# First norm of a hybrid decoder layer: w_ada in fp32 on SyncE's queue, rows multiplied by VectorE

### Which function is being tuned?

```python
mod = silu(c) @ w_ada + b_ada                      # c (16, 1024), w_ada (1024, 6*1024)
shift1, scale1, gate1, shift2, scale2, gate2 = split(mod, 6)
h = rms_norm(x, norm1_g) * (1 + scale1) + shift1   # x (16, 2048, 1024) float32
x = x + gate1 * token_mixer(h, w_in, ...)          # w_in holds w_qk, w_v, w_z, w_xbc, w_dt
h = rms_norm(x, norm2_g) * (1 + scale2) + shift2
x = x + gate2 * conv_ffn(h, w_up, ..., w_down)
```

### Which lines change?

SyncE, not GpSimd, loads the two blocks of w_ada, in fp32, ahead of x; the products take fp32 operands. GpSimd keeps the statistics; VectorE multiplies the rows, the first two groups before it takes the modulation products out of PSUM, the third behind the evictions of the first group, the fourth behind those of the second. w_v and w_z are asked for after the third group's statistics instead of after the second group.

```diff
@@ -576,8 +576,7 @@
     r = Room(0)
     xts = r.ring("xt", 8, [128, 1024])
     xn_a = r.ring("xn", 8, [128, 1024])
-    wa = r.ring("wa", 2, [128, 8, 1024], BF16)
-    r = Room(YR + 40 * KB)
+    wa = r.ring("wa", 2, [128, 8, 1024])
     junk_a = r.one("junk", [128, 1024], BF16)
 
     r = Room(YR)
@@ -726,7 +725,7 @@
             e.wait_ge(*u.empty)
             for fc in range(8):
                 for k in range(8):
-                    i = e.mm(u.t[:, fc * NSEQ:(fc + 1) * NSEQ], wa[m][:, k, fc * 128:(fc + 1) * 128], sc_b[:, k, :],
+                    i = e.mm(u.t[:, fc * NSEQ:(fc + 1) * NSEQ], wa[m][:, k, fc * 128:(fc + 1) * 128], cT[:, k, :],
                              k == 0, k == 7)
             i.then_inc(*u.filled)
 
@@ -1295,6 +1294,8 @@
         e.ts(a_bc[:], a_bc[:], -1.0, None, ALU.mult).then_inc(*dve_prep.tick("a"))
         e.wait_ge(*act_prep.at("c"))
         e.copy(sc_b[:], cT[:]).then_inc(*dve_prep.tick("sc_b"))
+        dve_norm(e, 0, 0)
+        dve_norm(e, 0, 1)
         ob, _ = _PF["b_ada"]
         e.wait_ge(*d_const[0].at())
         for m in (1, 0):
@@ -1306,6 +1307,14 @@
                 dve_scale(e, scl1, 1, "g1")
         e.wait_ge(*PS.of("ada", 0).out)
         e.wait_ge(*dve_prep.at("s", 1))
+
+    def dve_norm(e, b, q4):
+        for i in range(4):
+            t = q4 * 4 + i
+            e.wait_ge(*rooted.at(b, 0, q4, i, 1))
+            if q4 > 1:
+                e.wait_ge(*PS.of("nt", b, 0, q4 - 2, 7).full)
+            e.ts(xn_a[t % 8][:], xts[t % 8][:], nstat[:, 2, t:t + 1], None, ALU.mult).then_inc(*xnormed.tick(b, 0, q4, i))
 
     def dve_scale(e, sx, mi, gname):
         og, _ = _PF[gname]
@@ -1591,8 +1600,6 @@
 
 
     def pool_ada(e, zero, big):
-        for m in (1, 0):
-            e.dma(wa[m][:], wada_d[m]).then_inc(*d_wa[m].tick())
         e.memset(ones_f[:], 1.0)
         e.memset(ones_b[:], 1.0)
         e.memset(mean_b[:], 1.0 / 128)
@@ -1615,17 +1622,13 @@
                 e.wait_ge(*PS.of("late", p - 2).full)
             e.dma(wap[p % 2][:], wada_d[m][:, :, half * 512:(half + 1) * 512]).then_inc(*d_wap[p % 2].tick(p))
 
-    def pool_norm(e, b, w, q4, src, xn):
+    def pool_norm(e, b, w, q4):
         for i in range(4):
             t = q4 * 4 + i
             e.wait_ge(*squared.at(b, w, q4, i))
             e.ts(nstat[:, 1, t:t + 1], nstat[:, 0, t:t + 1], 1.0 / D, EPS, ALU.mult, ALU.add).then_inc(*rooted.tick(b, w, q4, i, 0))
             e.wait_ge(*rooted.at(b, w, q4, i, 0))
             e.tt(nstat[:, 2, t:t + 1], nstat[:, 1, t:t + 1], mhalf[:, 0:1], ALU.pow).then_inc(*rooted.tick(b, w, q4, i, 1))
-            e.wait_ge(*rooted.at(b, w, q4, i, 1))
-            if q4 > 1:
-                e.wait_ge(*PS.of("nt", b, w, q4 - 2, 7).full)
-            e.ts(xn[t % 8][:], src(t), nstat[:, 2, t:t + 1], None, ALU.mult).then_inc(*xnormed.tick(b, w, q4, i))
 
     def pool_first_x(e, b):
         e.dma(wdt[:], wdt_d).then_inc(*d_wdt[0].tick(b))
@@ -1867,6 +1870,8 @@
     def sp_ada(e):
         for i, (t, src) in enumerate(((pfm[:], pfm_d), (pbc[:], pbc_d), (cT[:], cT_d))):
             e.dma(t, src).then_inc(*d_const[i].tick())
+        for m in (1, 0):
+            e.dma(wa[m][:], wada_d[m]).then_inc(*d_wa[m].tick())
 
     def sp_norm(e, b):
         for tt in range(16):
@@ -2102,6 +2107,8 @@
             if b == 0:
                 for q4 in range(4):
                     dve_turned(e, b, 0, q4, scl1, 0)
+                    if q4 < 2:
+                        dve_norm(e, b, q4 + 2)
             dve_ssd(e, b)
             dve_attn(e, b)
             dve_tail(e, b)
@@ -2117,8 +2124,8 @@
             if b == 0:
                 pool_first_x(e, b)
                 for q4 in range(4):
-                    pool_norm(e, b, 0, q4, lambda tt: xts[tt % 8][:], xn_a)
-                    if q4 == 1:
+                    pool_norm(e, b, 0, q4)
+                    if q4 == 2:
                         pool_first_vz(e, b)
             pool_ssd(e, b, minus)
             pool_attn(e, b, zero)
```

### Where does the old version spend its time?

One profiled execution on the slowest core, in us unless ns is written; L12 is line 12 of the kernel. 1 busy time (PEld: TensorE's weight loads), 2 busy tenths in 40 slices (PEclk: granted clock), 3 DMA queues, 4 the chain that ended last, 5 costly groups with the idle time before them and its releaser, 6 DMA issues.

```text
span 2644.4 us, 50147 instructions; the slowest of 8 cores (2625.4 to 2644.4 us)
## 1 busy us (share of the span) xinstructions
PE 2390.9 (90%) x14176; PEld 1244.4 (47%) x14440; DVE 1583.8 (60%) x3128; ACT 1495.5 (57%) x2966; POOL 1007.9 (38%) x1366
## 2 busy tenths in 40 slices
PE   2788888669989999999999899889997999999998
PEld 2534444335555554444454444445554554444444
DVE  1668774436663366557484799747775337474754
ACT  3566665548884354436272777679987336352432
POOL 4445555221114543335353355621111553333333
PEclk9899999879999999999999999999999999999999
DMA  9675657566423245536343222142212217353441
GB/s 215 132 147 109 131 105 152 164 154 108 109 74 120 65 139 171 155 102 193 97 134 112 73 58 76 42 141 66 66 50 96 105 49 229 93 158 98 125 128 48
DMA packets 115848, 303.37 MB, mean 115 GB/s; under 512 B 13584, under 2 KB 32336, under 8 KB 113728
## 3 DMA queue, kind: packets, MB, share of 16 engines
q1 hardware_dynamic: 98864, 253.95, 30.3%
q0 software_dynamic: 16720, 46.21, 11.9%
HBM read 308.23 MB, written 54.87 MB: 137 GB/s over the span
## 4 chain that ended last, share of the span: by engine, by line
PE 68%; DMA 9%; issue 7%; DVE 6%; ACT 6%; POOL 3%; SPq 1%; DVEq 0%; ACTq 0%; POOLq 0%; another core or an unknown queue 0%
PE ps L114 61%; PE ps L117 4%; PE ps L121 4%; DMA wof<-w_out 3%; DVE accv L139 2%; DMA xt<-x 2%; DMA wx<-scr_wx 2%; ACT agv L124 1%; DVE agv L139 1%; SPq L162 1%; POOL actT L127 1%; ACT junk L124 1%; ACT L124 1%; DMA wv<-w_v 1%; POOL wob L136 1%
## 5 line engine op out<-in xcount | busy, mean ns | idle before, releaser
L114 PE MATMUL ps<-hT,wup 128*128 128x512 bf16 x2759 | 612.6, 379 | 3.0
L139 DVE SCALAR_TENSOR_TENSOR agv<-ps,pfm_sb,agv 128x511 f32<-128x511 f32 x704 | 481.8, 743 | 53.7 <-ACT agv L124 38.9
L114 PEld LDWEIGHTS ps<-hT,wup 128*128 128x128 bf16 x2816 | 275.5, 98 | 327.8
L124 ACT ACTIVATE agv<-ps,pfm_sb 128x512 f32<-128x512 f32 x352 | 266.3, 777 | 259.9 <-POOL actT L127 166.0
L124 ACT ACTIVATE PT<-ps 128x512 bf16<-128x512 f32 (+3 forms) x640 | 318.8, 537 | 95.4 <-PE ps L114 78.7
L127 POOL TENSOR_TENSOR actT<-agv 128x512 bf16<-128x512 f32 x176 | 224.3, 1274 | 369.9 <-ACT agv L124 338.2
L114 PE MATMUL ps<-wdn,actT 128*128 128x512 bf16 x1377 | 307.2, 379 | 3.1 <-POOL actT L127 1.4
L127 DVE TENSOR_TENSOR tb<-ps,gate_bc 128x512 f32<-128x512 f32 x128 | 88.5, 691 | 336.7 <-PE ps L114 336.7
L127 POOL TENSOR_TENSOR x<-x,tb 128x512 f32<-128x512 f32 x128 | 162.7, 1271 | 328.4 <-DVE tb L127 306.6
L117 PE MATMUL ps<-vtok,PT 128*128 128x129 bf16 x2176 | 233.7, 225 | 55.2 <-POOL PT L158 42.5
L114 PE MATMUL ps<-hT,wqk 128*128 128x512 bf16 x999 | 263.2, 392 | 12.3 <-DVE kT L139 5.0
(11 more groups left out here) (181 smaller groups left out, 3608.2 us busy)
## 6 DMA issues: line engine op xcount, KB each, us to landing
wup<-scr_wup SPq DMA_DIRECT2D x176, 512.0 KB, 3.7
mk<-scr_mask SPq DMA_DIRECT2D x96, 256.0 KB, 3.9
x<-x SPq DMA_DIRECT2D x48, 512.0 KB, 4.3
wx<-scr_wx SPq DMA_DIRECT2D x82, 256.0 KB, 3.0
y<-x SPq DMA_DIRECT2D x32, 512.0 KB, 5.3
scr_wup<-w_up POOLq DMA_DIRECT2D x22, 512.0 KB, 8.3
wdn<-scr_wdown SPq DMA_DIRECT2D x22, 512.0 KB, 5.0
scr_v<-vst SPq DMA_DIRECT2D x64, 132.0 KB, 1.8
```

Source lines behind the costliest of these rows:

```text
L114: return NO_INST if self.h is None else self.h.matmul(out, lhsT=lhsT, rhs=rhs, start=start, stop=stop)
L124: return NO_INST if self.h is None else self.h.activation(out=out, in_=in_, func=func, **kw)
L139: return NO_INST if self.h is None else self.h.scalar_tensor_tensor(out=out, in0=in0, scalar=scalar, in1=in1, op0=op0, op1=op1)
```

### How fast was the old version?

| | before |
|---|---|
| median of 3 runs | 2639.64 us (2639.27 to 2646.36) |
| profiled execution, own time | 2646.0 us |
| its span (slowest core) | 2644.4 us |
| spans of the 8 cores | 2625.4 to 2644.4 us |
| mean granted clock | 0.970 to 0.976 |
| TensorE busy | 2390.9 us (90%) |
| VectorE busy | 1583.8 us (60%) |
| ScalarE busy | 1495.5 us (57%) |
| GpSimd busy | 1007.9 us (38%) |

### Did it help?

Slower: a run takes 0.67% more time than it did.

The changed kernel is slower: 2659.11 us median (2655.78 to 2672.32, 6 runs) against 2642.21 us for the kernel before (6 runs), ratio 1.0067, 95% interval 1.0046 to 1.0087. That is about 17 us, with 12 to 23 us in the interval.

What follows compares the result with a forecast made beforehand. At the kernel's front the loads were taken to bound the time first, GpSimd afterwards. Gains of 4.0 and 5.2 us less 1.5 for VectorE made 7.7 us, giving 2632 us, range 2624 to 2642.

Steps and rivals of the forecast that it cites:

- The fp32 products cost TensorE at most twice 64 x 0.2 us = 13 us each, by the fp32 transposes: Modulation products at the kernel's front: each block of 64 fp32 matmuls was priced from transposes at 13 us at most.
- stays hidden: Second modulation product on TensorE: started near 31 us instead of 34.6, it ends before the eighth tile's rows are ready.
- The strongest way to the other side: Front: fp32 products at 0.4 us each, w_ada landing no earlier than 34.6 us, transposes from 60 us; end near 2648 us.
- The eighth tile comes 4 us earlier: Loads at the front: w_ada leaves the converting queue, its 8.4 MB take 25 instead of 29 us; 4.0 us gained.
- The prediction's rates: Load queues at the front: estimated by bytes read at 290 GB/s for the converting queue and 334 for the other.
- The way from the eighth tile to dt: Behind the eighth tile's square: ScalarE paces instead of GpSimd, 27.5 us to the dt products, 5.2 less than before.
- VectorE's order: VectorE multiplies eight tiles before emptying the two modulation banks, which the first transposes want again; 1.5 us taken off the gain.
- ScalarE's two rounds: Behind the eighth tile: one square, two rounds of four evictions and four squares on ScalarE, 16.4 us.
- w_v and w_z are asked for at about the time of before: Later weight loads: GpSimd reaches their place no later, and w_v's first product comes 40 us later; no cost counted.
- The gain should reach the end: Behind the front almost all is TensorE in one order, so the 7.7 us gained should show in the whole time.

### Why was the prediction wrong?

It said 2632 us, 7.7 us faster; the kernel took 2659.11 us against 2642.21, 17 us slower. The main cause of the loss is the price of an fp32 matmul on TensorE: the 128 small modulation products took 54.74 us in fp32 against 2 x 1.84 us in bf16, they stand in TensorE's order before the first transposes, and so those began at 74.82 instead of 46.72 us. With the products alone put back to bf16, and all else of the change kept, the ratio to the kernel before was 1.0003 (0.9977 to 1.0029) and the matmuls for dt, which need all of the first norm, started at 79.05 us instead of 101.59.

**The step that failed: "The fp32 products cost TensorE at most twice 64 x 0.2 us = 13 us each, by the fp32 transposes", and so the second "stays hidden".** It took 0.2 us for a matmul from the fp32 transposes, 6.50 us for 32. One fp32 matmul of the products costs 0.428 us (54.74 / 128), and the 64 for each block of w_ada 27.4 us. The count in the profile shows why a transpose is no measure: 32 fp32 transposes are 32 records, 128 fp32 matmuls are 256, each with its own weight load, and such a record takes 0.214 us, about what a transpose takes. The same doubling stands in the row of the single matmul of da_tok with tri_f, which the kernel before has as well, and in that of four matmuls of da with tri_f; here they are from the timeline of the changed kernel:

```profile
110.12 0.41 PEld L114 LDWEIGHTS ps<-da_tok,tri_f 128*128 128x128 f32 x2
...
110.34 0.59 PE L114 MATMUL ps<-da_tok,tri_f 128*128 128x256 f32 x2
...
112.93 1.05 PE L114 MATMUL ps<-tri_f,da 128*128 128x128 f32 x8
```

A record of theirs takes 0.295 us with 256 moving columns and 0.131 us with 128, in stretches at a granted clock of 1.00; one of the products has 2 and takes 0.214 us. So it is not the columns that set the price of the products. Their weight loads fill 54.69 of the 54.74 us, and TensorE came out of them at the pace of the lower clock: the 3 us behind them hold 16 transposes, as many as 3 us at a granted clock of 0.50. In bf16 a matmul of the same shape takes 0.029 us.

The Trainium skill, "FP8 and Floating Point Precision", section TensorE Precision Notes, has true fp32 in four passes through the array; the Trainium skill, "TensorE: Matmul & The Clock Gate", section LDWEIGHTS, has a weight load of 128 columns at 128/1.2 = 107 ns. An estimate from the two is 427 ns a matmul; the trace, with 428 ns for a matmul of the products, agrees, but the four matmuls of da with tri_f took less, 262 ns each. The Trainium skill, "TensorE: Matmul & The Clock Gate", section on weight-path perf modes, says that the fast weight load is for types other than fp32; the trace agrees in that a matmul with 128 columns of bf16 weights takes 29 ns in the products and one with fp32 weights 428.

**The strongest way to the other side had the right price and the wrong end.** It put 0.4 us a matmul and came to 2648 us, with transposes from 60 us. It let only the second block of products start at the landing of its weights. But the first, begun at 20.2 us, runs to about 47.6 us, past the landing of the second block of w_ada (34.9 us), so both stand in a row: 20.2 + 54.7 = 75 us. With the first block of products computed twice the transposes moved by another 27.8 us, to 102.58.

**"The eighth tile comes 4 us earlier" was mis-sized.** By the medians over the eight cores it was squared at 50.2 us in the changed kernel and at 50.1 with the bf16 products, against 50.8 before: 0.6 to 0.7 us earlier, while the cores of one run differ by 1.5 us and more. The second block of w_ada was asked for at 2.9 us and had landed 32.0 us later, at 34.9, on core 4 of the changed kernel; the matmuls on it started at 34.61 us in the kernel before, and with the bf16 products and the fp32 load at 33.51. By the medians over the cores these starts are 35.0 and 34.1 us, and 34.1 us too where GpSimd's queue converted and VectorE multiplied the rows: the fp32 load on the other queue was not faster. The prediction's rates came from shares of the two queues over 150 us, with other transfers in them. Both kernels keep the DMA engines full in this stretch (shares of 0.97 and 0.96 from 20 to 40 us), and both read the same 8.4 MB of w_ada; the fp32 one writes twice as much of it. Since w_ada now goes ahead of x on one queue, the first tile came 6.7 us later (37.83 against 31.10).

**The way from the eighth tile to dt was right in its sum, partly by luck.** Forecast were 27.5 us and 1.5 us for VectorE's order, 29.0 in all, against 32.7 before; measured were 28.8 us with bf16 products and 28.7 with VectorE's rows alone, against 32.3 before (medians over the cores). Its terms missed to both sides. On the slowest core of the run with bf16 products (29.5 us) the evictions waited 3.6 us for VectorE to empty the two modulation banks, where 1.5 was taken off; ScalarE's two rounds took 14.9 us (54.29 to 69.18) instead of 16.4; from there to the last transposes it was 3.1 us instead of 2, and these took 5.5 instead of 6.5. VectorE needs 0.75 us for a tile's multiplication, GpSimd 1.12. With the fp32 products kept and the rows back on GpSimd, dt came another 7.3 us later.

**"w_v and w_z are asked for at about the time of before" was wrong, without a price.** w_v was asked for at 86.74 us against 57.33, since GpSimd's third group waits for ScalarE's squares, and those for the products; with bf16 products it was asked for at 63.24. In the changed kernel its first product started at 113.82 us, and no wait for the load stands before it.

**"The gain should reach the end"** holds for the loss within its interval: 18.6 us at dt (medians over the cores), 16.9 in the medians of the time. For a gain of 4.3 or 4.4 us at dt, which the two variants without fp32 products had, it stays open: their ratios, 1.0003 and 0.9994, have intervals of about 0.3% to each side, 7 us and more. With the price of the products right the forecast gain of 7.7 us would still have been too large at dt, by some 3 us, and that is the eighth tile's term. Whether the range, 2624 to 2642 us, would then have held the time is not shown: the medians of the two variants, 2642.99 and 2641.64 us, lie on both sides of its upper end.

### What carries over to other kernels?

Before an operand is left in fp32 for want of a conversion, price the matmul by a row of the same kind, and count its records: here 128 fp32 matmuls were 256 records of 0.214 us, fifteen times the bf16 price, for outputs of two columns. A small product that stands first in an in-order engine's queue is hidden only while all its pieces end before the work behind it has its data: here they began at 20.2 us and the first rows to be transposed were ready at about 46.5, so some 28 of the 54.7 us were paid. Where fp32 weights are in SBUF already, their upper halves can be read as bf16 in place (a truncation, step of two elements): that took 1.84 us a block of 64 matmuls here, as the converted copy did. And compare medians over the cores: the slowest core of one run against that of another made a gain of 4.3 us look like 6.1.

### What did the runs show of the hardware?

The fp32 transposes went at two paces, and the clock column does not show where the first rise was. TensorE's clock has two levels, 1.2 GHz (0.50 in the column) and 2.4 GHz (1.00). The windows below give stretch, length; busy us and count for TensorE, its weight loads, VectorE, ScalarE, GpSimd; granted clock, DMA share, GB/s. First the changed kernel: the end of the products, the transposes right behind them, the transposes after that. Then the kernel before: its start, and transposes in a stretch at 0.50. Last the changed kernel with the first block of 64 products computed twice, two windows of its transposes:

```profile
71.90:74.90 3.00, 3.00 (x16) 3.00 (x16) 0.00 (x0) 0.00 (x0) 0.00 (x0) 1.00 0.00 0
74.90:77.90 3.00, 3.00 (x16) 3.00 (x16) 0.98 (x2) 0.95 (x2) 0.00 (x0) 1.00 0.00 0
78.20:81.20 3.00, 3.00 (x30) 3.00 (x29) 2.43 (x3) 2.49 (x4) 0.00 (x0) 1.00 0.01 3
```

```profile
0.00:20.00 20.00, 0.00 (x0) 0.00 (x0) 0.47 (x2) 3.00 (x4) 6.42 (x23) 1.00 0.89 142
58.00:61.00 3.00, 3.00 (x16) 3.00 (x15) 0.81 (x1) 2.82 (x7) 2.54 (x5) 0.50 0.78 259
```

```profile
102.60:107.10 4.50, 4.50 (x23) 4.50 (x24) 1.74 (x3) 1.56 (x2) 0.00 (x0) 1.00 0.00 0
107.40:110.40 3.00, 3.00 (x30) 3.00 (x29) 1.62 (x2) 2.63 (x5) 0.19 (x1) 1.00 0.01 3
```

At a granted clock of 0.50 3 us hold 16 records of transposes. Right behind the products it is 16 too, and from 78.2 us on 30, though the column reads 1.00 in all three windows, as it does where TensorE was idle. So TensorE came out of 54.7 us of fp32 products without a gap at the pace of the lower level, and rose 3 us into the transposes; after 82.05 us of products it was the same, 23 records in 4.5 us and then 30 in 3. The first group of the kernel before also began so, 25 records in the 5.0 us from 47.2 us, under a column of 1.00. Behind the first fall that it shows the column fits the pace. The long products gave nothing back by the clock. What did give something back is that two groups stood ready: 64 transposes went in 8.80 us without a gap, most of them at the upper pace, where the kernel before took 6.45 and 6.12 us for its first two groups, with a gap of 4.5 us between them.

The products themselves had 16 records in 3 us, the count of the transposes at 0.50. Whether they would be shorter at the upper level no run shows. An estimate from the row of da with tri_f, 0.131 us a record with more columns at 1.00, is 0.26 us a matmul and some 34 us for the 128. Why the products did not raise the clock and the transposes did stays open.
